# The weighted sum of an expert layer's value rows, moved from VectorE to TensorE as matmuls with diagonal weight matrices

## The diff under test

TensorE does the weighted sum. For each slot ScalarE multiplies the gate by the Gelu (one column at a time), and then writes the identity matrix scaled by that column, a 128x128 matrix with the tokens' weights on its diagonal, into one of eight buffers. TensorE multiplies this diagonal matrix with the two halves of the v row (512 columns each) and accumulates over the 128 slots in two PSUM banks; its completion frees the ring's buffer and the diagonal's. Queries and key scores of the next tile are split into four blocks that TensorE does after fixed slots, with two PSUM buffers each. VectorE keeps the dot products, the selection (from slot 24 on) and the final gate and residual, and the accumulator is no longer cleared.

```diff
-    LAG = 6
-    FIRST_SIDE = 18
+    FIRST_SIDE = 24
+    DIAGS = 8
+    QUERY_AT, SCORE_AT = (2, 22, 42, 62), (8, 28, 48, 68)
+    ident = k["ident"]
...
-        pq = held.enter_context(nc.psum_tensor(n + "pq", [P, QG, P], F32))
-        pc = held.enter_context(nc.psum_tensor(n + "pc", [P, QG, NK], F32))
+        spread_w = [sb(f"spread{r}", [P, P]) for r in range(DIAGS)]
+        pq = [held.enter_context(nc.psum_tensor(n + f"pq{b}", [P, QB, P], F32)) for b in range(2)]
+        pc = [held.enter_context(nc.psum_tensor(n + f"pc{b}", [P, QB, NK], F32)) for b in range(2)]
+        sums = [held.enter_context(nc.psum_tensor(n + f"sum{b}", [P, 512], F32)) for b in range(2)]
...
                 for j in range(RING, SLOTS):
-                    pool.wait_ge(summed, n * (SLOTS + 1) + j - RING + 2)
+                    pool.wait_ge(summed, n * SLOTS + j - RING + 1)
                     pass_waits(pool, passed)
                     gather(pool, j, ix)
...
+            def queries(pe, m, b):
+                if b == 0:
+                    pe.wait_ge(hT_in, m * 16 + 16)
+                if b >= 2 or not first(m):
+                    pe.wait_ge(q_moved, m * BLOCKS + b - 1)
+                for g in range(QB):
+                    for c in range(KD):
+                        last = pe.matmul(pq[b % 2][:, g, :], wq[:, c, (QB * b + g) * P:(QB * b + g + 1) * P], hT[:, c, :],
+                                         start=(c == 0), stop=(c == KD - 1))
+                last.then_inc(q_mm, 1)
+
+            def key_scores(pe, m, b):
+                pe.wait_ge(q_moved, m * BLOCKS + b + 1)
+                if b >= 2 or not first(m):
+                    pe.wait_ge(s_moved, m * BLOCKS + b - 1)
+                for g in range(QB):
+                    last = pe.matmul(pc[b % 2][:, g, :], qT[b % 2][:, g, :], keys[:, QB * b + g, :], start=True, stop=True)
+                last.then_inc(s_mm, 1)
...
             def tensor_step(pe, i, n, m, n_seg):
-                if m is not None:
-                    select_tensor(pe, m)
+                for o in range(SLOTS):
+                    pe.wait_ge(spread, n * SLOTS + o + 1)
+                    for half in range(2):
+                        last = pe.matmul(sums[half][:, :], spread_w[o % DIAGS][:, :],
+                                         ring[o % RING][:, D + half * 512:D + half * 512 + 512],
+                                         start=(o == 0), stop=(o == SLOTS - 1))
+                    last.then_inc(summed, 1)
+                    if m is not None and o in QUERY_AT:
+                        queries(pe, m, QUERY_AT.index(o))
+                    if m is not None and o in SCORE_AT:
+                        key_scores(pe, m, SCORE_AT.index(o))
...
             def scalar_step(sc, i, n, m, n_seg):
                 side = iter(()) if m is None else select_scalar(sc, m)
+                sc.wait_ge(ga_ready, n + 1)
                 for g in range(SLOTS // GROUP):
                     cols = slice(g * GROUP, (g + 1) * GROUP)
                     sc.wait_ge(dotted, n * SLOTS + (g + 1) * GROUP)
                     sc.activation(ge[:, cols], dots[:, cols], ACT.Gelu).then_inc(bent, 1)
-                    if g % 5 == 3 and g < 20:
-                        next(side, None)
+                    sc.wait_ge(bent, n * (SLOTS // GROUP) + g + 1)
+                    for o in range(g * GROUP, (g + 1) * GROUP):
+                        sc.activation(w[:, o:o + 1], ga[:, o:o + 1], ACT.Copy, scale=ge[:, o:o + 1]).then_inc(weighed, 1)
+                    sc.wait_ge(weighed, n * SLOTS + (g + 1) * GROUP)
+                    for o in range(g * GROUP, (g + 1) * GROUP):
+                        if o >= DIAGS:
+                            sc.wait_ge(summed, n * SLOTS + o - DIAGS + 1)
+                        sc.activation(spread_w[o % DIAGS][:, :], ident[:, :], ACT.Copy, scale=w[:, o:o + 1]).then_inc(spread, 1)
+                    if g % 5 in (1, 3) and g < 20:
                         next(side, None)
                 for _ in side:
                     pass
...
             def vector_step(dve, i, n, m, n_seg):
...
-                for j in range(SLOTS + LAG):
-                    if j < SLOTS:
-                        dve.wait_ge(gathered[j % RING], before[j % RING < SLOTS % RING] + 16 * (j // RING + 1))
-                        if j:
-                            dve.wait_ge(dotted, n * SLOTS + j)
-                        dve.tensor_tensor_reduce(junk[:, :], ring[j % RING][:, 0:D], h[:, :], 1.0, 0.0, ALU.mult,
-                                                 ALU.add, dots[:, j:j + 1]).then_inc(dotted, 1)
+                for j in range(SLOTS):
+                    dve.wait_ge(gathered[j % RING], before[j % RING < SLOTS % RING] + 16 * (j // RING + 1))
+                    if j:
+                        dve.wait_ge(dotted, n * SLOTS + j)
+                    dve.tensor_tensor_reduce(junk[:, :], ring[j % RING][:, 0:D], h[:, :], 1.0, 0.0, ALU.mult,
+                                             ALU.add, dots[:, j:j + 1]).then_inc(dotted, 1)
                     if j >= FIRST_SIDE:
                         next(side, None)
                         next(side, None)
-                    o = j - LAG
-                    if o >= 0:
-                        if o % GROUP == 0:
-                            cols = slice(o, o + GROUP)
-                            g = o // GROUP + 1
-                            dve.wait_ge(bent, n * (SLOTS // GROUP) + g)
-                            dve.tensor_tensor(w[:, cols], ge[:, cols], ga[:, cols], ALU.mult).then_inc(weighed, 1)
-                            dve.wait_ge(weighed, n * (SLOTS // GROUP) + g)
-                        dve.wait_ge(summed, n * (SLOTS + 1) + o + 1)
-                        dve.scalar_tensor_tensor(acc[:, :], ring[o % RING][:, D:2 * D], w[:, o:o + 1], acc[:, :],
-                                                 ALU.mult, ALU.add).then_inc(summed, 1)
                 for _ in side:
                     pass
-                dve.wait_ge(summed, (n + 1) * (SLOTS + 1))
                 dve.wait_ge(ag_in, 16 * (n_seg + 1))
-                dve.tensor_tensor(acc[:, :], acc[:, :], ag[:, :], ALU.mult).then_inc(finished, 1)
-                dve.wait_ge(finished, n * 2 + 1)
+                dve.wait_ge(summed, (n + 1) * SLOTS)
+                for half in range(2):
+                    cols = slice(half * 512, half * 512 + 512)
+                    dve.tensor_tensor(acc[:, cols], sums[half][:, :], ag[:, cols], ALU.mult).then_inc(finished, 1)
+                dve.wait_ge(finished, n * 3 + 2)
                 dve.wait_ge(x_in, n * 16 + 16)
                 dve.tensor_tensor(x[:, :], x[:, :], acc[:, :], ALU.add).then_inc(finished, 1)
                 if m is not None:
-                    dve.wait_ge(finished, n * 2 + 2)
-                    dve.memset(acc[:, :], 0.0).then_inc(summed, 1)
                     normalise(dve, m)
```

More of the change, by code:

```diff
@@ L2053, in all_tiles @@
             step(eng, hi - 1, hi - 1 - lo, None, n_seg)
-        with stage(nc, "ix_ready", "ga_ready", "h_in", "x_in", "ag_in", "dotted", "bent", "weighed", "summed", "finished", "stored",
+        with stage(nc, "ix_ready", "ga_ready", "h_in", "x_in", "ag_in", "dotted", "bent", "weighed", "spread", "summed", "finished", "stored",
                    "hT_in", "q_mm", "q_moved", "s_mm", "s_moved", "topped", "did", "expd", "selected", "chose", "passed"
-                   ) as (block, ix_ready, ga_ready, h_in, x_in, ag_in, dotted, bent, weighed, summed, finished, stored,
+                   ) as (block, ix_ready, ga_ready, h_in, x_in, ag_in, dotted, bent, weighed, spread, summed, finished, stored,
                          hT_in, q_mm, q_moved, s_mm, s_moved, topped, dve_did, expd, selected, chose, passed):
@@ L2074, in sync_step @@
                     sp.dma_start(h[:, :], tile(h_tok, i + 1)).then_inc(h_in, 16)
-                sp.wait_ge(finished, n * 2 + 2)
+                sp.wait_ge(finished, n * 3 + 3)
                 sp.dma_start(tile(xs, i), x[:, :]).then_inc(stored, 16)
@@ L2104, in pool_step @@
                     for j in sorted(range(RING), key=lambda j: (j - SLOTS) % RING):
-                        pool.wait_ge(summed, n * (SLOTS + 1) + SLOTS - RING + (j - SLOTS) % RING + 2)
+                        pool.wait_ge(summed, n * SLOTS + SLOTS - RING + (j - SLOTS) % RING + 1)
                         pass_waits(pool, passed)
@@ L2111, in _ @@
                 all_tiles(pool, gather_first, pool_step)
[L2114 to L2118, removed]
-                for b in range(BLOCKS):
[L2120 to L2128, removed]
@@ new lines, in key_scores, with tensor_first @@
+            def key_scores(pe, m, b):
[5 more added lines that the diff above has]
+                last.then_inc(s_mm, 1)
+            def tensor_first(pe):
+                for b in range(BLOCKS):
+                    queries(pe, 0, b)
+                    key_scores(pe, 0, b)
@@ L2134, in _ @@
             @block.tensor
             def _(pe):
```

(7 more changed lines are left out.)

## The program it belongs to

```python
def peer(h, wq, sub_keys, u, v):
    ...
    def block(xb):
        q = (xb @ wq).reshape(PEER_BLOCK, PEER_HEADS, 2, PEER_QDIM // 2)
        s = jnp.einsum("thpc,hpnc->thpn", q, sub_keys).astype(jnp.float32)
        sv, si = lax.top_k(s, PEER_TOPK)
        cand = sv[:, :, 0, :, None] + sv[:, :, 1, None, :]
        ...
        top_s, top_pos = lax.top_k(cand.reshape(PEER_BLOCK, PEER_HEADS, PEER_TOPK * PEER_TOPK), PEER_TOPK)
        ...
        gate = jax.nn.softmax(top_s, axis=-1).astype(xb.dtype)
        ue = jnp.take(u, idx, axis=0)
        ve = jnp.take(v, idx, axis=0)
        act = jax.nn.gelu(jnp.einsum("thkd,td->thk", ue, xb), approximate=False)
        return jnp.einsum("thk,thkd->td", gate * act, ve)
```

## Where the time went without the edit

| | |
|---|---|
| median of 3 executions | 6595.84 us (6592.56 to 6596.48) |
| profiled execution | 6593.84 us, span 6592.0 us |
| VectorE busy | 4779.5 us (73%) |
| TensorE busy | 2361.9 us (36%) |
| GpSimd busy | 1569.1 us (24%) |
| ScalarE busy | 699.0 us (11%) |
| DMA | 1735.52 MB, mean 263 GB/s; the gathers' queue 1342.26 MB, 54.9% of 16 engines' span |

### Profiler output for the unedited kernel

The page is one execution under the profiler, slowest core; times in us unless marked ns, Lnnn a source line. Parts: engine busy times, 40 slices in busy tenths (PEclk is TensorE's granted clock), DMA queues, the critical chain, the costliest instruction groups (busy, mean ns, idle before and its releaser), DMA issues. The chain is left out here.

```text
span 6592.0 us, 78520 instructions
## 1 busy us (share of the span) xinstructions
PE 2361.9 (36%) x27728; PEld 1722.2 (26%) x27728; DVE 4779.5 (73%) x8587; ACT 699.0 (11%) x1519; POOL 1569.1 (24%) x1404
## 2 busy tenths in 40 slices
PE   9698888876510110201001000488463102010000
PEld 1245887874310110201001000246233102010000
DVE  0325555544499899998989999662327989989988
ACT  0103333320100000000000000114110000000000
POOL 0000000000023334333333344000002333333443
PEclk9799999998755555655555555688686556555555
DMA  7434222248579999999999999523735999999998
GB/s 310 144 109 141 66 75 75 61 108 249 195 282 337 357 334 353 347 339 357 335 352 343 348 383 387 179 71 122 281 140 222 335 359 337 338 354 336 362 382 327
DMA packets 551924, 1735.52 MB, mean 263 GB/s; under 512 B 70722, under 2 KB 338418, under 8 KB 382068
## 3 DMA queue, kind: packets, MB, share of 16 engines
q0 software_dynamic: 184320, 1342.26, 54.9%
q1 hardware_dynamic: 311412, 345.23, 15.7%
q10 hardware_dynamic: 55808, 43.10, 2.0%
HBM read 1607.63 MB, written 122.88 MB: 263 GB/s over the span
## 5 line engine op out<-in xcount | busy, mean ns | idle before, releaser
L2086 POOL DMA_INDIRECT pe_ring<-in_experts,pe_ix x1180 | 1404.6, 1190 | 2324.4 <-DVE pe_acc L2321 2290.3
L2307 DVE CUSTOM_DVE_ANT_0 pe_junk<-pe_ring,pe_h 128x1024 f32<-128x1024 f32 x1280 | 1563.9, 1222 | 170.2 <-DMA pe_ring<-in_experts,pe_ix 141.8
L2321 DVE SCALAR_TENSOR_TENSOR pe_acc<-pe_ring,pe_w,pe_acc 128x1024 f32<-128x1024 f32 x1280 | 1637.4, 1279 | 36.4 <-DVE pe_w L2318 0.9
L2122 PE MATMUL pe_pq<-pe_hT,pe_wq 128*128 128x128 f32 x2560 | 341.8, 302 | 1192.2 <-DMA pe_hT<-scratch_h_feat 1192.2
L2122 PEld LDWEIGHTS pe_pq<-pe_hT,pe_wq 128*128 128x128 f32 x2560 | 340.0, 219 | 1194.9 <-issue 1156.2
L2127 PE MATMUL pe_pc<-pe_keys,pe_qT 128*128 128x128 f32 x320 | 75.7, 410 | 1406.6 <-ACT pe_qT L2145 1406.6
L2167 ACT ACTIVATE pe_ge<-pe_dots 128x4 f32<-128x4 f32 x320 | 65.7, 205 | 3630.9 <-DVE pe_dots L2307 3630.9
L2127 PEld LDWEIGHTS pe_pc<-pe_keys,pe_qT 128*128 128x128 f32 x320 | 64.7, 300 | 1414.2 <-ACT pe_qT L2145 1414.2
L2086 POOL DMA_INDIRECT pe_ring<-in_experts,pe_chosen x100 | 109.1, 1091 | 1316.9 <-DVE pe_chosen L2266 1243.3
L898 POOL COPY rk_value<-rk_raw 128x256 f32<-128x256 f32 x24 | 9.6, 400 | 1042.2 <-POOLq L62 601.8
L635 PE MATMUL pj_ps<-pj_w,pj_xm 128*128 128x512 f32 x512 | 219.9, 592 | 0.0
(11 more groups left out here) (301 smaller groups left out, 5184.1 us busy)
## 6 DMA issues: line engine op xcount, KB each, us to landing
ada_w<-in_ada_w SPq DMA_DIRECT2D x24, 2048.0 KB
rk_raw<-scratch_parts SPq DMA_DIRECT2D x48, 512.0 KB, 4.8
scratch_parts<-pj_o SPq DMA_DIRECT2D x42, 512.0 KB, 3.7
pe_ring<-in_experts,pe_ix POOLq DMA_INDIRECT x1180, 6.3
pe_wq<-in_peer_wq SPq DMA_DIRECT2D x16, 1024.0 KB, 13.5
scratch_mb<-rk_mbo SPq DMA_DIRECT2D x48, 256.0 KB, 2.8
scratch_kv<-gh_kvo SPq DMA_DIRECT2D x12, 1024.0 KB, 5.5
rs_map<-scratch_mb SPq DMA_DIRECT2D x22, 512.0 KB, 9.2
```

The source lines that it names most:

```text
L2086: pool.indirect_dma_start(ring[j % RING][:, :], None, table, bass.IndirectOffsetOnAxis(ap=index[:, j:j + 1], axis=0)).then_inc(gathered[j ...
L2122: last = pe.matmul(pq[:, g, :], wq[:, c, g * P:(g + 1) * P], hT[:, c, :], start=(c == 0), stop=(c == KD - 1))
L2307: dve.tensor_tensor_reduce(junk[:, :], ring[j % RING][:, 0:D], h[:, :], 1.0, 0.0, ALU.mult, ALU.add, dots[:, j:j + 1]).then_inc(dotted, 1)
L2321: dve.scalar_tensor_tensor(acc[:, :], ring[o % RING][:, D:2 * D], w[:, o:o + 1], acc[:, :], ALU.mult, ALU.add).then_inc(summed, 1)
```

## Expected

VectorE bound tiles with selection; gathers would bind all tiles after. Eight tiles go from 394 to 339 plus about 13 us, saving about 42 each, 336 in all; two last tiles gain nothing: 6260 us, range 6160 to 6430.

## Timing with the edit

The edit saved 7.0% of the run time.

Median of 4 executions 6131.58 us (6123.69 to 6139.91), before 6595.26 us (4 executions, 6592.56 to 6596.48): a ratio of 0.9298, 95% interval 0.9282 to 0.9314, faster by 464 us. The forecast was 6260 us with a range of 6160 to 6430 us, so the direction was right and the gain was 128 us larger than forecast, outside the range. Profiled execution: 6132.65 us, span 6130.8 us.

What follows compares the result with a forecast made beforehand.

Steps and rivals of the forecast that it cites:

- VectorE bound the tiles with selection, and the gathers would bind after: Expert stage, tiles with selection: VectorE busy 94%, 3.08 us per slot; after the change gathers bind at 2.65 us.
- What VectorE would still need with selection: VectorE per slot after the change: some 1.3 us for dot product and accumulator read, about 2.2 us with selection.
- a slot's gather costs 2.65 us: Every slot brings 128 rows of 8 KB, 1.05 MB; at 396 GB/s and DMA share 0.99 that is 2.65 us.
- the last tile of each layer gains nothing: The two last tiles, without selection, were taken as already bound by the gathers, gaining nothing to speak of.
- more gathers would be in flight: Ring: a slot is held for about four slots, so about five gathers stay in flight, more than before.
- a tile's turn (the passage from one tile to the next) and the query blocks cost 13 us: Each of eight tiles with selection pays about 13 us for its turn and query blocks that hold up the sums.
- TensorE's pace would suffice in spite of its clock: TensorE's two matmuls per slot take 1.7 us, or 2.1 us at a granted clock of 0.79, still below 2.65.
- the fear: TensorE's clock stays at 1.2 GHz through pauses: 3.4 us per slot, near 7450 us in all; chance of slower 0.07.
- ScalarE's writes are free: ScalarE's eight small writes per four slots, 0.2 to 0.3 us each, take some 2 us in every 10, free.

## Afterwards

### Why the forecast had the direction right and the gain too small

**What made the kernel faster.** The 1279 ns pass left VectorE, the engine that set the pace wherever selection ran, and the ring's buffers came free sooner. Runs on the old kernel did each alone. VectorE had two passes of 1.22 and 1.28 us for every slot and was busy 94% of the time wherever selection ran; with the second pass narrowed to 64 columns in the old kernel, and nothing else changed, the time went from 6607.61 to 6264.55 us (ratio 0.9474), and with such a pass put back into the changed kernel it went to 6686.0 us (one execution). So the relief alone is worth 343 us in the old kernel, where the change gave 464. And the old order held each ring buffer until six slots after its dot product, so that few gathers were in flight; with the lag cut from six to four and all work left on VectorE the old kernel took 6426.86 us (0.9722), and with the narrow pass as well 6051.99 us (0.9155). The changed kernel (0.9298) does both at once, since TensorE takes the pass and frees a buffer sooner: outside its landing a buffer was occupied for 10 x 3.07 - 6.3 = 24.4 us before and for 10 x 2.66 - 11.8 = 14.8 us after. With two buffers fewer, and VectorE and TensorE as busy as before, it took 6512.76 us, 381 us more.

Tiles with selection, by run; in flight is the median landing time (of all gathers) over the time per slot:

| kernel | us per tile | landing us | gathers in flight | VectorE busy |
|---|---|---|---|---|
| before | 393.2 | 6.3 | 2.1 | 367 of 386 us |
| before, lag of four | 379.4 | 6.8 | 2.3 | 364 of 372 us |
| before, narrow sum | 359.0 | 7.8 | 2.8 | 246 of 347 us |
| changed, eight buffers | 378.5 | 8.9 | 3.0 | 217 of 366 us |
| changed | 340.6 | 11.8 | 4.4 | 217 of 337 us |
| changed, dot product of 64 columns, half of the sums | 341.6 | 13.9 | 5.2 | 92 of 341 us |
| narrow sum, lag of four | 332.1 | 12.5 | 4.8 | 246 of 328 us |

In the first two rows VectorE is busy for 95 and 98% of the time and mostly sets the pace itself, so that landed buffers wait for it. In the next two it has long pauses, and the gathers come too slowly. In the last three they run near their full rate between the turns (2.54 to 2.56 us per slot from slot 20 to 120). The mean number in flight doesn't say everything: with eight buffers it is 3.0 and the tile takes 378.5 us, with the narrow sum it is 2.8 and the tile takes 359.0 us, and where no selection interrupts VectorE the same narrow sum reached 415 GB/s with 2.9. How evenly the buffers come free may be what differs; that wasn't shown.

**That VectorE bound the tiles with selection, and the gathers would bind after: right in the main.** VectorE was busy 369 of 393 us there, and some of its pauses were for want of gathers, as the shorter lag took 14 us per tile out. The changed kernel's tiles run at 409 to 420 GB/s between the turns, and with the dot product cut to 64 columns and half of TensorE's sums left out it took 6126.94 us, the same. What VectorE would still need with selection was put at 2.2 us per slot; the old kernel's window gives 374.11 / 130 - 1.28 = 1.6 us, and 217 us per 128 slots, 1.7 us, were measured. This had no effect, as either is below the gathers.

**That a slot's gather costs 2.65 us: this is the step that failed.** It was read from the old kernel's last tile, 396 GB/s at a DMA share of 0.99, as the rate at which the DMA engines are full, though VectorE was busy 37.12 of 40 us in the same row. The measured rate is 420 GB/s, 2.50 us per slot. The share is made of the time that packets took, and that time wasn't constant: the same 184320 packets of the gathers' queue took 54.9% of 16 x 6592.0 us before, 0.31 us each, and 53.3% of 16 x 6130.8 us after, 0.28 us each. So the old kernel showed 0.94 at 345 GB/s and 0.98 at 383 GB/s, and the changed one 1.01 at 420. Why a packet took longer before isn't shown. Over the tiles with selection the term was too high by (2.65 - 2.50) x 128 = 19 us each. The Trainium skill, in DMA: Bandwidth & Descriptors, section Bandwidth, has 425 GB/s measured for a 16 MB load and 435 GB/s as the ceiling; the 420 GB/s of this trace agree with it. By the 425 GB/s an estimate for the slot is 2.47 us.

**That the last tile of each layer gains nothing: wrong for the same reason.** These tiles went from 346.1 and 355.5 us to 327.2 and 325.3 us, 49 us together. They had seemed to be bound by the gathers at their full rate; in truth the buffers came free too late. With a lag of four the old kernel reached 420 GB/s there with VectorE still doing both passes, and with the second pass narrowed and the lag of six kept it reached 415 GB/s. The forecast had noticed that more gathers would be in flight and gave it no term in the sum.

**That a tile's turn (the passage from one tile to the next) and the query blocks cost 13 us: a little low.** A tile with selection takes 340.6 us on average (2724.4 us for eight). Between the turns a slot took 2.54 us on average, so 128 slots are 325 us and some 15 us go to the turn; against the best rate, 2.50 us per slot and 320 us, it is 21 us. At one turn VectorE waited 10.56 us for the last sums and GpSimd 14.89 us for a free buffer; after another, TensorE did no sum for 15 us, as it waited for the features of the next tile and did the first query block, and GpSimd waited 15.26 us. The three terms together: each of the eight tiles saved 52.6 us and not 42, and the two last ones 24.5 us each and not 0; 8 x 10.6 + 49 = 134 us, less 9.5 us for a later start, is the miss of 128 us within 4 us.

**That TensorE's pace would suffice in spite of its clock: right.** In a tile with selection it is busy 280 of 337 us at a mean granted clock of 0.92, where the fear was 1.2 GHz throughout (0.50). The sums took 2464.0 us for 1280 slots, 1.9 us each, where 2.1 were forecast. TensorE works in bursts there, with pauses of 1 to 4 us between them, and most of the stretch ran at 2.4 GHz. The Trainium skill, TensorE: Matmul & The Clock Gate, Part 1, says that the throttled state is the default and activity releases it; the trace agrees, with 0.50 in the old kernel's last tile, where TensorE had nothing to do, and 0.93 in the changed one's.

**That ScalarE's writes are free: right**, though the price was a little low: 284 ns for a column and 391 ns for a 128x128 diagonal, 82 of 337 us per tile in all.

### What to carry to other kernels

A DMA share near 1 is no proof that the DMA is at its ceiling: look at GB/s, at what else is busy in the same row, and at how many gathers are in flight (the landing time over the time per slot), and compare with the best rate seen. When a pass leaves the busy engine, ask also when the buffer it read comes free; here a single number, the lag of the old kernel, was worth 2.8% by itself. And a ring can be too short by little: two buffers fewer cost 381 us here.

### What the runs showed of the hardware

- Gathers of 128 rows of 8 KB by indirect DMA ran at up to 421 GB/s on this core, 2.50 us each, and no variant here went beyond. With landing times of 11.8 to 13.9 us (4.4 to 5.2 in flight) the rate was the same. It is the gathers' rate and not the DMA engines' limit: while the kernel's first 2 MB loads run, 20 to 60 us from the start, the old kernel's trace has 429 GB/s, at the same DMA share of 1.01.
- The DMA share doesn't grow in step with the rate: 0.94 at 345 GB/s, 0.98 at 383, 1.01 at 420 and at 429.
- VectorE's narrow weighted sum, 128x64 in place of 128x1024, took 278 ns in place of 1279 ns.
- ScalarE's write of a single column with a per-partition factor took 284 ns on average and 0.86 us for four in a row (timeline), and 128 columns took 391 ns, so nearly all of it is a cost that doesn't grow with the columns; Gelu on four columns at once took 205 ns.
